# A gated delta rule in an encoder block: the w rows and the query rows share one product with the state, outputs become token rows, and the head norm runs by token tiles

## The chip, the cores and the metric

The kernel runs on one core of one Trainium2 chip. The metric is device time in microseconds (us), from the median of repeated executions. Lower is better. The core's engines run side by side and hand work to each other through semaphores: TensorE (PE in the profile, with PEld for its weight loads), VectorE (DVE), ScalarE (ACT), GpSimd (POOL) and SyncE (SP), which here issues most of the DMAs.

## What is computed

One layer of a bidirectional encoder over 1024 + 256 tokens with a model width of 1024. Two branches read the same projection: a gated delta rule, run forward and backward, and an attention. The change touches the delta rule's scan over chunks of 64 tokens, and the norm and gate of its output:

```python
def step(state, inp):                       # one chunk of 64 tokens, one head
    qd_i, aqk_i, u_i, w_i, kd_i, gl_i = inp
    v_new = u_i - einsum("bhck,bhkv->bhcv", w_i, state)
    o = einsum("bhck,bhkv->bhcv", qd_i, state) + einsum("bhcs,bhsv->bhcv", aqk_i, v_new)
    state = state * exp(gl_i)[..., None, None] + einsum("bhck,bhcv->bhkv", kd_i, v_new)
    return state, o
...
o_dn = rms_norm(o_fwd + o_bwd, dn_out_norm) * silu(dn_z)     # by head of 128 columns
y_dn = o_dn @ w_dn_branch
```

There are 8 value heads on 4 key heads, 128 wide; everything is float32.

## The kernel before

The program is a chain of phases: head (first norm), projection, the state passes (`phase_delta`), attention, and a tail that holds all products behind it.

**State passes.** The 1280 tokens are 10 tiles of 128 tokens, and each tile is two chunks (steps). A unit is one tile and one key head: two value heads forward and two backward, so four states, and 40 units of two steps each. The backward direction works on the mirrored tile and in the other half of it (`half_at`), so that in each step one direction uses partitions 0 to 63 and the other 64 to 127. The order of every engine is written out by hand. TensorE has five kinds of products, all float32:

- `w_rows` (L1181), once in a unit: four products of the full 128x128 array, whose result ScalarE copies to `nw` (L1240).
- `new_values` (L1147 and L1148): u and minus w times the state, accumulated into one bank. The results are 64 rows, so the two directions sit in the two column halves of the array.
- `from_state` (L1158): query times state, four products of the full array whose moving side is 64 wide. The state is the weight side and the result has value channels as rows.
- `from_values` (L1167 and L1170): the inner product of the chunk, added to the output, and the update of the state. Both contract over 64 tokens, so the two directions sit in the two row halves of the array; both give 128 rows.

VectorE copies the new values out (L1205) and updates the states (L1217). ScalarE copies the finished outputs to `st_ob` (L1247), three units deep, and SP stores each unit to `dn_o` in HBM in two DMAs (L1125). In the same queue SP issues, ahead of the first store, the inputs of tiles 1 and 2 and the first operands of the attention, and after every fourth unit the inputs of a tile three ahead. GpSimd prepares scaled operands one or more units ahead.

**Tail, attention branch.** Eight products (`tile_attn(j)`, L1673) of 8 steps (k) each, every step nine matmuls. Between them the delta output is normed, one head at a time over all 1280 tokens, with channels as rows: GpSimd loads both directions and the gate, adds (L1642), ScalarE squares, TensorE sums over the rows with a matrix of ones (`head_sums`, L1690, three chunks into two banks), ScalarE takes logarithm and exponential with a table load each (L1764, L1779, L1782), VectorE multiplies (L1927, L1932), GpSimd stores the head (L1635). The three chunks stand in TensorE's queue between two products. During the last product the heads come back as `x_lo` (L1605), ScalarE and VectorE split each into two parts, and `tile_branch(0)` consumes them step by step; the last head stays in SBUF.

Of the kernel before, what the change touches and what calls it, by code (L numbers as in the profile page):

```python
# [1060 lines left out]
def phase_delta(core, cols, first, src, dst, at_src):  # L1061
# [11 lines left out]
    with ExitStack() as c2:  # L1073
        t = lambda name, n, shape: sb(nc, c2, "st_" + name, [P, n] + shape)
        late = [state_inputs(nc, c2, f"st_in{z}") for z in range(1, DEPTH)]
        vb, kd, qd, nw = t("vb", RING, [4, P]), t("kd", RING, [4, P]), t("qd", RING, [4, P]), t("nw", RING, [4, P])
# [6 lines left out]
        half = lambda h: slice(CH * h, CH * h + CH)  # L1083
        ps_w = core.ps[0].rearrange("p (c t) -> p c t", c=4)
        ps_vn = [core.ps[1 + s][:, 0:2 * P].rearrange("p (h v) -> p h v", h=2) for s in range(2)]
        bank = lambda s, d: core.ps[3 + 2 * s + d]
        ps_o = [[bank(s, d)[:, 0:2 * CH].rearrange("p (h t) -> p h t", h=2) for d in range(2)] for s in range(2)]
        ps_s = [[bank(s, d)[:, 2 * CH:2 * CH + 2 * P].rearrange("p (h t) -> p h t", h=2) for d in range(2)] for s in range(2)]
# [12 lines left out]
        with nc.Block() as block:  # L1101
            @block.sync
            def _(e):
# [16 lines left out]
                for n in range(UNITS):  # L1120
                    it, g = divmod(n, QKH)
                    e.wait_ge(o_out[1], n + 1)
                    for d in range(2):
                        i = tile_at(it, d)
                        e.dma_start(dst[d, 2 * g:2 * g + 2, :, i * P:(i + 1) * P].rearrange("h p t -> p h t"),  # L1125
                                    ob[:, n % OUTS, 2 * d:2 * d + 2, :]).then_inc(stored[n % OUTS], 16)
                    if g == QKH - 1 and it + DEPTH < NT:
                        load(it + DEPTH)
                for r in range(OUTS):
                    e.wait_ge(stored[r], 32 * len(range(r, UNITS, OUTS)))  # L1130
# [3 lines left out]
            def _(e):  # L1134
                def new_values(n, step):
                    it, g = divmod(n, QKH)
                    e.wait_ge(S.w_out, n + 1)
                    if n >= 1:
                        e.wait_ge(vnew_ready[step], n)
# [4 lines left out]
                    for c in (0, 2, 1, 3):  # L1144
                        d, hd = divmod(c, 2)
                        h = half(half_at(step, d))
                        e.matmul(ps_vn[step][h, hd, :], u_b[it % DEPTH][:, d, 2 * g + hd, h], vb[:, n % RING, c, :], start=True, stop=False)  # L1147
                        ins = e.matmul(ps_vn[step][h, hd, :], nw[:, n % RING, c, h], state[:, g, c, :], start=False, stop=True)  # L1148
                    ins.then_inc(vn_full[step], 1)

                def from_state(n, step):
                    it, g = divmod(n, QKH)
                    if n >= 1:
                        e.wait_ge(o_out[step], n)
                        e.wait_ge(updated[step], n)
                    for c in range(4):
                        d, hd = divmod(c, 2)
                        e.matmul(ps_o[step][d][:, hd, :], state[:, g, c, :], qd[:, n % RING, c, half(half_at(step, d))],  # L1158
                                 start=(hd == 0), stop=False, skip_group_check=True)

                def from_values(n, step):
                    it, g = divmod(n, QKH)
                    e.wait_ge(vnew_ready[step], n + 1)
                    for hd in range(2):
                        for d in range(2):
                            h = half(half_at(step, d))
                            e.matmul(ps_o[step][d][:, hd, :], vnew[h, step, hd, :], aqk[it % DEPTH][h, d, 2 * g + hd, :], start=False, stop=True, skip_group_check=True)  # L1167
                        for d in range(2):
                            h = half(half_at(step, d))
                            ins = e.matmul(ps_s[step][d][:, hd, :], kd[h, n % RING, 2 * d + hd, :], vnew[h, step, hd, :], start=False, stop=True, skip_group_check=True)  # L1170
# [15 lines left out]
                for n in range(UNITS + 1):  # L1186
                    if n < UNITS:
                        new_values(n, 0)
                    if n + 1 < UNITS:
# [10 lines left out]
            def _(e):  # L1200
                def take_values(n, step):
# [3 lines left out]
                    e.tensor_copy(vnew[:, step], ps_vn[step]).then_inc(vnew_ready[step], 1)  # L1205
# [19 lines left out]
                for n in range(UNITS + 1):  # L1225
                    if n < UNITS:
                        inputs_of(e, n)
                        take_values(n, 0)
                        update(n, 0)
                    if n >= 1:  # L1230
                        take_values(n - 1, 1)
# [3 lines left out]
            def _(e):  # L1235
                def w_out(n):
# [3 lines left out]
                    e.activation(nw[:, n % RING], ps_w, ACT.Copy).then_inc(S.w_out, 1)  # L1240

                def output(n, step):
                    e.wait_ge(updated[step], n + 1)
                    if step == 0 and n >= OUTS:
                        e.wait_ge(stored[n % OUTS], 32 * (n // OUTS))
                    for d in range(2):
                        ins = e.activation(ob[:, n % OUTS, 2 * d:2 * d + 2, half(half_at(step, d))], ps_o[step][d], ACT.Copy)  # L1247
# [3 lines left out]
                for n in range(UNITS + 1):  # L1251
                    if n + 1 < UNITS:
                        w_out(n + 1)
                    if n < UNITS:
                        output(n, 0)
# [209 lines left out]
def tile_attn(j):  # L1465
    return j
# [670 lines left out]
```

## Time and profile before

| what | us |
|---|---|
| median of 3 runs | 3000.66 (2998.62 to 3002.49) |
| span of the profiled execution, first to last instruction | 2995.9 |
| TensorE busy in it | 2858.7 (95%) |
| VectorE, ScalarE, GpSimd busy in it | 1538.8, 924.2, 318.0 |

The profiled execution's own time is listed only as its span. It lies 4.8 us under the median of the timed runs, which holds what lies around a span and the spread of the runs. In the views, a row of a timeline gives the start, the busy time, the engine, the line, the operation, output<-inputs, shapes, the count, and in brackets the idle time before and what ended it. TensorE's float32 products appear as two records each (two passes), its other products here as one. In a form as `64*128 64x128` the first pair is the rows and columns of the array that are used, the second what streams through.

### The profile page before, as it was taken

What the parts mean: (1) busy time and instruction counts of PE and PEld (TensorE: products, weight loads), DVE (VectorE), ACT (ScalarE), POOL (GpSimd) and SP (SyncE); (2) the same over time, 40 slices, a digit from 0 to 9 for tenths busy, and PEclk for the clock granted to TensorE, in tenths of its full rate; (3) what the DMA queues carried; (4) which work ended last, traced back from release to release, by engine and by line L of the source; (5) the groups of instructions that cost most, each with busy time, mean ns of one, the idle gap of its engine ahead of it and who ended that gap; (6) DMA issues with size and microseconds to landing.
All of it is one profiled execution on the core that took longest, in us unless ns stands there. A gap on an engine that the chain in (4) does not pass through costs nothing. (4 is left out here: it accounts for less than half of the span.)

```text
span 2995.9 us, 40698 instructions
## 1 busy us (share of the span) xinstructions
PE 2858.7 (95%) x17223; PEld 2423.7 (81%) x17223; DVE 1538.8 (51%) x2164; ACT 924.2 (31%) x1244; POOL 318.0 (11%) x418
## 2 busy tenths in 40 slices
PE   6999999999987999899989999999999999999998
PEld 5878888878776999788877788888888888888787
DVE  4556638996783444577743442334434433434732
ACT  4674443124421222344434321411111111111321
POOL 0000110000005666000012001100000000000200
PEclk8999999999998999999999999999999999999999
DMA  6227975226648573211035531111111111111221
GB/s 200 62 85 179 238 223 153 82 64 214 155 155 248 161 203 98 73 36 36 19 124 211 195 126 50 37 36 36 36 42 36 36 42 36 36 36 30 65 55 51
DMA packets 304500, 299.65 MB, mean 100 GB/s; under 512 B 53478, under 2 KB 258864, under 8 KB 303552
## 3 DMA queue, kind: packets, MB, share of 16 engines
q1 hardware_dynamic: 297824, 261.47, 29.6%
q0 software_dynamic: 6496, 35.59, 3.4%
q8 instruction: 137, 2.24, 0.3%
q14 instruction: 43, 0.35, 0.0%
HBM read 205.67 MB, written 84.79 MB: 97 GB/s over the span
## 5 line engine op out<-in xcount | busy, mean ns | idle before, releaser
L176 ACT ACTIVATE w_hi<-w_stage 128x1024 fp32r<-128x1024 f32 x149 | 157.3, 1056 | 947.3 <-PE psum L1673 926.7
L1673 PE MATMUL psum<-x_hi,w_hi 128*128 128x512 f32 (+1 forms) x1536 | 386.2, 360 | 7.6 <-issue 4.8
L1673 PE MATMUL psum<-x_lo,w_hi 128*128 128x512 f32 (+1 forms) x1536 | 383.8, 358 | 0.0
L1673 PE MATMUL psum<-x_hi,w_lo 128*128 128x512 f32 (+1 forms) x1536 | 383.1, 358 | 0.0
L714 PE MATMUL psum<-u_hi,w_hi 128*128 128x512 f32 (+1 forms) x1272 | 341.5, 377 | 18.6 <-DVE w_lo L185 11.1
L1956 DVE TENSOR_TENSOR tail_h<-tail_h,psum 128x1280 f32<-128x1280 f32 x136 | 202.1, 1486 | 248.8 <-PE psum L1673 248.8
L714 PE MATMUL psum<-u_lo,w_hi 128*128 128x512 f32 (+1 forms) x1272 | 318.7, 359 | 0.0
L714 PE MATMUL psum<-u_hi,w_lo 128*128 128x512 f32 (+1 forms) x1272 | 317.7, 358 | 0.0
L1673 PEld LDWEIGHTS psum<-x_hi,w_hi 128*128 128x128 f32 x1536 | 256.1, 188 | 53.8 <-issue 7.9
L1673 PEld LDWEIGHTS psum<-x_lo,w_hi 128*128 128x128 f32 x1536 | 255.6, 188 | 45.5
L1673 PEld LDWEIGHTS psum<-x_hi,w_lo 128*128 128x128 f32 x1536 | 255.5, 188 | 45.5
L714 PEld LDWEIGHTS psum<-u_hi,w_hi 128*128 128x128 f32 x1272 | 215.8, 189 | 72.9 <-issue 26.6
L185 DVE TENSOR_TENSOR w_lo<-w_stage,w_hi 128x1024 fp32r<-128x1024 f32 x149 | 189.5, 1272 | 106.3 <-ACT w_hi L176 105.8
L714 PEld LDWEIGHTS psum<-u_lo,w_hi 128*128 128x128 f32 x1272 | 212.0, 189 | 37.7
L714 PEld LDWEIGHTS psum<-u_hi,w_lo 128*128 128x128 f32 x1272 | 211.9, 189 | 37.8
L1997 DVE SCALAR_TENSOR_TENSOR tail_g<-psum,tail_t 128x1280 f32<-128x1280 f32 x32 | 47.8, 1493 | 315.6 <-PE psum L1673 300.8
L1673 PE MATMUL psum<-tail_mid_hi,w_hi 128*128 128x512 f32 (+1 forms) x768 | 193.0, 359 | 4.1 <-DVE tail_h L1956 4.1
L1673 PE MATMUL psum<-tail_mid_lo,w_hi 128*128 128x512 f32 (+1 forms) x768 | 191.4, 357 | 0.0
L1673 PE MATMUL psum<-tail_mid_hi,w_lo 128*128 128x512 f32 (+1 forms) x768 | 191.1, 357 | 0.0
L1673 PEld LDWEIGHTS psum<-tail_mid_hi,w_hi 128*128 128x128 f32 x768 | 127.2, 188 | 30.8 <-issue 9.0
L864 DVE SCALAR_TENSOR_TENSOR pj_y<-psum,par,pj_y 128x1022 f32<-128x1022 f32 (+3 forms) x128 | 107.1, 878 | 87.0 <-ACT pj_y L725 85.3
L1673 PEld LDWEIGHTS psum<-tail_mid_hi,w_lo 128*128 128x128 f32 x768 | 127.3, 188 | 22.7
(229 smaller groups left out, 3904.5 us busy)
## 6 DMA issues: line engine op xcount, KB each, us to landing
w_stage<-in_w_in_dram SPq DMA_DIRECT2D x53, 512.0 KB, 5.3
w_stage<-in_w_up_dram SPq DMA_DIRECT2D x32, 512.0 KB, 4.2
w_stage<-in_w_down_dram SPq DMA_DIRECT2D x32, 512.0 KB, 3.6
dc_rows<-rows_gc_beta SPq DMA_DIRECT2D x40, 256.0 KB, 6.3
gates<-pj_out SPq DMA_DIRECT2D x16, 640.0 KB, 4.6
at_q_in<-at_qk SPq DMA_DIRECT2D x8, 1280.0 KB, 5.9
dn_o<-st_ob SPq DMA_DIRECT2D x80, 128.0 KB, 2.0
tail_g<-gates SPq DMA_DIRECT2D x16, 640.0 KB, 6.1
```

Source lines behind the costliest of these rows:

```text
L176: e.activation(self.hi[:, J % 2, :] if out is None else out, src, ACT.Copy).then_inc(self.high_done, 1)
L185: e.tensor_tensor(lo, src, hi.bitcast(F32), ALU.subtract).then_inc(self.split, 1)
L714: ins = e.matmul(acc_chunk(core, t % 2, c), w[:, k, :], xs[:, k, n0:n1], start=(k == 0 and n == 0), stop=(k == KT - 1 and n == 2))
L864: ins = e.scalar_tensor_tensor(y[:, n0:n1], acc[:, n0 + o:n1 + o], tap, y[:, n0:n1], ALU.mult, ALU.add)
L1673: ins = e.matmul(acc_chunk(core, t % 2, c), wt[:, k, cols], x(k)[:, n0:n1], start=(k == 0 and n == 0), stop=(k == n_k - 1 and n == 2))
L1956: e.tensor_tensor(hT[:, o, :], hT[:, o, :], acc_all(core, t % 2), ALU.add).then_inc(S.acc_free, 1)
L1997: e.scalar_tensor_tensor(relu, acc_all(core, t % 2), 0.0, tmp[:, :], ALU.max, ALU.mult).then_inc(S.acc_free, 1)
```

## The change

**State passes.** `st_qw` holds, for each state and each half of the tile, 64 columns of minus w and 64 columns of queries. `new_values` first issues the four u products (half of the columns each), then four products of the full array with the state on the moving side: 64 rows of the result are the new values, the other 64 the part of the output that comes from the state, now with tokens as rows. `from_state` is gone. In `from_values` the inner product of the chunk takes 64 rows to the other 64 rows of the same bank, so it uses a quarter of the array (64 rows, 64 columns); the update of the state keeps its form (64 rows, 128 columns). The result banks rotate in threes. VectorE's copy of the new values becomes two copies of 64 partitions. ScalarE copies the output as soon as the sums are there, before `w_out`, and the queue order on TensorE and VectorE is both `new_values` first. A unit is stored in four DMAs of 64 token rows.

**Tail.** The output is normed by tiles of 128 tokens with tokens as rows: GpSimd loads 128x1024 of each direction (the gate and the store in runs of 128 columns), adds, ScalarE squares, VectorE sums by head, ScalarE takes logarithm and exponential of 128x8, VectorE scales, TensorE turns four heads at a time into a bank (`turn_heads`, behind every fifth step of a product), VectorE multiplies by gain and gate, GpSimd stores. The calls stand at fixed steps of the products. All eight heads come back from HBM, once all ten tiles are stored.

```diff
-        vb, kd, qd, nw = t("vb", RING, [4, P]), t("kd", RING, [4, P]), t("qd", RING, [4, P]), t("nw", RING, [4, P])
+        vb, kd, qw = t("vb", RING, [4, P]), t("kd", RING, [4, P]), t("qw", RING, [4, 2, P])
...
+        values = [core.ps[i].rearrange("p (c v) -> p c v", c=4) for i in (1, 2, 7)]
...
-                    for c in (0, 2, 1, 3):
-                        d, hd = divmod(c, 2)
-                        h = half(half_at(step, d))
-                        e.matmul(ps_vn[step][h, hd, :], u_b[it % DEPTH][:, d, 2 * g + hd, h], vb[:, n % RING, c, :], start=True, stop=False)
-                        ins = e.matmul(ps_vn[step][h, hd, :], nw[:, n % RING, c, h], state[:, g, c, :], start=False, stop=True)
+                    for c in range(4):
+                        ins = e.matmul(ps_vo(n, step)[:, c, :], qw[:, n % RING, c, half_at(step, c // 2), :], state[:, g, c, :],
+                                       start=False, stop=False, skip_group_check=True)
                     ins.then_inc(vn_full[step], 1)
-
-                def from_state(n, step):
...
                     for hd in range(2):
                         for d in range(2):
-                            h = half(half_at(step, d))
-                            e.matmul(ps_o[step][d][:, hd, :], vnew[h, step, hd, :], aqk[it % DEPTH][h, d, 2 * g + hd, :], start=False, stop=True, skip_group_check=True)
+                            i = half_at(step, d)
+                            e.matmul(ps_vo(n, step)[half(1 - i), 2 * d + hd, :], aqk[it % DEPTH][half(i), d, 2 * g + hd, :], vnew[half(i), step, hd, :],
+                                     start=False, stop=True, skip_group_check=True)
...
                 for n in range(UNITS + 1):
                     if n < UNITS:
                         new_values(n, 0)
+                    if n >= 1:
+                        new_values(n - 1, 1)
+                    if n < UNITS:
+                        from_values(n, 0)
                     if n + 1 < UNITS:
                         w_rows(n + 1)
-                    if n < UNITS:
-                        from_state(n, 0)
-                        from_values(n, 0)
                     if n >= 1:
-                        new_values(n - 1, 1)
-                        from_state(n - 1, 1)
                         from_values(n - 1, 1)
...
                 w_out(0)
                 for n in range(UNITS + 1):
+                    if n < UNITS:
+                        output(n, 0)
                     if n + 1 < UNITS:
                         w_out(n + 1)
-                    if n < UNITS:
-                        output(n, 0)
...
+                def store_gated(i):
+                    for part in range(2):
+                        e.wait_ge(aux_free[part], i + 1)
+                    e.dma_start(d_og[:, :, own(i)].rearrange("n p t -> p n t"), by_head(b[i % 3])).then_inc(S.o_stored, 16)
+                    e.wait_ge(S.o_stored, 16 * i + 16)
...
+                for i in range(NT):
+                    if i == 1:
+                        load(2)
+                    e.wait_ge(o_landed[i % 3], 48 * (i // 3) + 48)
+                    e.tensor_tensor(a[i % 3], a[i % 3], b[i % 3], ALU.add).then_inc(S.added, 1)
+                    if i >= 1:
+                        store_gated(i - 1)
+                        if i + 2 < NT:
+                            load(i + 2)
+                store_gated(NT - 1)
...
+                def turn_heads(step):
+                    i, part = divmod(step - TURN_AT, TURN_EVERY)
+                    if not (0 <= i < NT and part < 2):
+                        return
+                    e.wait_ge(S.o_scaled, i + 1)
+                    aux_is_free(e, 2 * i + part)
+                    for h in range(HEADS):
+                        ins = e.transpose(aux(2 * i + part)[:, own(h)], a[i % 3][:, own(HEADS * part + h)], ct["ident"])
+                    ins.then_inc(S.aux_full, 1)
...
+                    for i in range(NT):
+                        if step == turn_step(i) - 4:
+                            sum_heads(i)
+                        if step == turn_step(i) - 2:
+                            scale_heads(i)
+                        for part_ in range(2):
+                            if step == turn_step(i) + part_ + 1:
+                                gate_heads(i, part_)
```

TensorE's queue in the state passes, before: the end of `new_values` of the second step of a unit, its `from_state` and `from_values`, and the start of the next unit (`st_vb` scaled values, `u_b` the inverse, `st_nw` minus w, `st_qd` queries, `aqk` the inner product, `st_kd` keys).

```order
L1147 MATMUL psum<-st_vb,first_u_b 64x128
L1148 MATMUL psum<-st_state,st_nw 64x128
L1158 MATMUL psum<-st_qd,st_state 128x64 x4
L1167 MATMUL psum<-first_aqk,st_vnew 128x64 x2
L1170 MATMUL psum<-st_vnew,st_kd 128x128 x2
L1167 MATMUL psum<-first_aqk,st_vnew 128x64 x2
L1170 MATMUL psum<-st_vnew,st_kd 128x128 x2
L1147 MATMUL psum<-st_vb,first_u_b 64x128
```

The same place now, from the start of one turn of the loop to `w_rows` (L1189); `st_qw` holds minus w and queries.

```order
L1154 MATMUL psum<-st_vb,first_u_b 64x128 x4
L1162 MATMUL psum<-st_state,st_qw 128x128 x4
L1154 MATMUL psum<-st_vb,first_u_b 64x128 x4
L1162 MATMUL psum<-st_state,st_qw 128x128 x4
L1174 MATMUL psum<-st_vnew,first_aqk 64x128 x2
L1178 MATMUL psum<-st_vnew,st_kd 128x128 x2
L1174 MATMUL psum<-st_vnew,first_aqk 64x128 x2
L1178 MATMUL psum<-st_vnew,st_kd 128x128 x2
L1189 MATMUL psum<-first_u_b,st_knb 128x128 x4
```

The row of L1158 is gone, u and w products stand apart, and L1174 has 64 result rows where L1167 had 128.

VectorE's queue in the tail, before: the result of an attention product, the split of a weight tile, and the two multiplications of one head.

```order
L1923 TENSOR_TENSOR tail_merged<-psum,tail_g 128x1280
L185 TENSOR_TENSOR w_lo<-w_stage,w_hi 128x1024
L1927 SCALAR_TENSOR_TENSOR tail_h<-tail_h,par,tail_t 128x1280
L1932 TENSOR_TENSOR tail_h<-tail_h 128x1280
L1923 TENSOR_TENSOR tail_merged<-psum,tail_g 128x1280
```

The same queue now, around the second and third token tile (L1953 sums by head, L1957 scales, L1962 gates one half of the heads).

```order
L1962 SCALAR_TENSOR_TENSOR tail_h<-psum,par,tail_h 128x512
L1953 TENSOR_REDUCE tail_s<-tail_h 128x8
L1962 SCALAR_TENSOR_TENSOR tail_h<-psum,par,tail_h 128x512
L1947 TENSOR_TENSOR tail_merged<-psum,tail_g 128x1280
L185 TENSOR_TENSOR w_lo<-w_stage,w_hi 128x1024
L1957 TENSOR_TENSOR tail_h<-tail_h,tail_s 128x1024
L1962 SCALAR_TENSOR_TENSOR tail_h<-psum,par,tail_h 128x512
L1953 TENSOR_REDUCE tail_s<-tail_h 128x8
```

The sum of the next tile (L1953) now stands between the two gates (L1962) of a tile.

## Rows read from the trace of the kernel before

**Rows 1.** The page's first line: span and instructions.

```profile
span 2995.9 us, 40698 instructions
```

**Rows 2.** Timeline of PE, one unit of the state passes: start, busy us, line.

```profile
1053.83 0.45 PE L1147 MATMUL psum<-st_vb,st_in_u_b 128*64 128x128 f32 x4
1054.10 0.40 PE L1148 MATMUL psum<-st_state,st_nw 128*64 128x128 f32 x4
1054.32 0.44 PE L1147 MATMUL psum<-st_vb,st_in_u_b 128*64 128x128 f32 x4
...
1054.90 1.16 PE L1181 MATMUL psum<-st_in_u_b,st_knb 128*128 128x128 f32 x8
1055.90 1.00 PE L1158 MATMUL psum<-st_qd,st_state 128*128 128x64 f32 x8
1056.83 0.44 PE L1167 MATMUL psum<-st_in_aqk,st_vnew 64*128 64x64 f32 x4
...
1057.92 0.45 PE L1147 MATMUL psum<-st_vb,st_in_u_b 128*64 128x128 f32 x4
...
1061.12 0.45 PE L1147 MATMUL psum<-st_vb,st_in_u_b 128*64 128x128 f32 x4
```

**Rows 3.** Timeline of PEld (weight loads) in the same unit.

```profile
1055.79 0.97 PEld L1158 LDWEIGHTS psum<-st_qd,st_state 128*128 128x128 f32 x8
```

**Rows 4.** Timelines of ACT and PE near the start of the state passes.

```profile
950.25 0.79 ACT L1247 ACTIVATE st_ob<-psum 128x128 f32<-128x128 f32 x4 [14.83 <-DMA dn_o<-st_ob]
950.89 0.63 ACT L1240 ACTIVATE st_nw<-psum 128x512 f32<-128x512 f32 x1
...
950.75 1.54 PE L1158 MATMUL psum<-st_qd,st_state 128*128 128x64 f32 x6 [8.66 <-ACT st_ob L1247]
```

**Rows 5.** Timelines of SP's queue and of ACT behind a tile's loads.

```profile
1031.83 17.32 SPq L1125 DMA_DIRECT2D dn_o<-st_ob  x8
...
1037.96 0.45 ACT L1247 ACTIVATE st_ob<-psum 128x128 f32<-128x128 f32 x2 [3.16 <-DMA dn_o<-st_ob]
```

**Rows 6.** The instructions of L1205: count, then ns min/median/max.

```profile
L1205 DVE COPY st_vnew<-psum x80: 424/425/426, 913.9 to 1214.6; 128x256 f32<-128x256 f32 x80
```

**Rows 7.** Chain that ended last, attention products of the tail: start, us, what.

```profile
1574.55 14.06 PE psum L1673 x72
...
1592.53 14.06 PE psum L1673 x72
```

**Rows 8.** Timeline of PE: first attention product, last step of the first branch product.

```profile
1534.56 0.81 PE L1673 MATMUL psum<-x_hi,w_hi 128*128 128x512 f32 x3 [0.96 <-PEq L1312]
...
1695.81 0.85 PE L1673 MATMUL psum<-x_hi,w_hi 128*128 128x512 f32 x3 [0.51 <-DVE x_lo L1938]
```

**Rows 9.** Timeline of POOL in the tail: an add, a store, the next loads.

```profile
1546.65 2.94 POOL L1642 TENSOR_TENSOR tail_h<-tail_h 128x1280 f32<-128x1280 f32 x1 [8.45 <-DMA tail_h<-z_silu]
...
1563.12 0.57 POOL L1635 DMA_DIRECT2D dn_gated<-tail_h  x1 [8.01 <-DVE tail_h L1932]
1566.66 1.05 POOL L1631 DMA_DIRECT2D tail_h<-dn_o  x2 [2.97 <-DMA dn_gated<-tail_h]
```

**Rows 10.** Costliest groups by line: busy us, mean ns of one, then idle time before.

```profile
L176 ACT ACTIVATE w_hi<-w_stage 128x1024 fp32r<-128x1024 f32 x149 | 157.3, 1056 | 947.3 <-PE psum L1673 926.7
...
L1391 DVE TENSOR_REDUCE at_stats<-psum 128x1 f32<-128x1024 f32 (+1 forms) x80 | 84.4, 1055 | 7.5 <-PE psum L1349 7.5
...
L1764 ACT ACT_TABLE_LOAD x10 | 12.8, 1283 | 0.2
```

**Rows 11.** Timeline of PE: four transposes between two matmuls near the end.

```profile
2795.17 0.60 PE L1722 MATMUL psum<-tri,tail_p 128*128 128x128 f32 x4
...
2795.52 0.83 PE L1673 MATMUL psum<-tail_mid_hi,w_hi 128*128 128x512 f32 x3
```

**Rows 12.** The DMAs of L630 (GpSimd's queue): issue ns, and landing.

```profile
L630 POOL DMA_DIRECT2D dn_u<-solve_work x8: 644/721/815, 887.4 to 891.8; - x8
...
DMA to landing us min/median/max: 3.5/3.8/3.9
```

More of the change, by code:

```diff
@@ L1083, in phase_delta, with ps_vo @@
         half = lambda h: slice(CH * h, CH * h + CH)
+        own_d = lambda d: slice(2 * d, 2 * d + 2)
         ps_w = core.ps[0].rearrange("p (c t) -> p c t", c=4)
[L1085 to L1088, printed above, removed]
+        ps_s = [[core.ps[3 + 2 * s + d][:, 0:2 * P].rearrange("p (h t) -> p h t", h=2) for d in range(2)] for s in range(2)]
+        values = [core.ps[i].rearrange("p (c v) -> p c v", c=4) for i in (1, 2, 7)]
+        def ps_vo(n, step):
+            turn = 2 * n + 2 if step else max(2 * n - 1, 0)
+            return values[turn % 3]
         def tile_at(it, d):
@@ L1134, in _, with values_free @@
             def _(e):
+                def values_free(n, step):
+                    if step == 1 and n >= 1:
+                        e.wait_ge(o_out[0], n + 1)
+                    elif step == 0 and n == 2:
+                        e.wait_ge(o_out[0], 1)
+                    elif step == 0 and n >= 3:
+                        e.wait_ge(o_out[1], n - 2)
                 def new_values(n, step):
                     it, g = divmod(n, QKH)
+                    values_free(n, step)
+                    for hd in range(2):
+                        for d in range(2):
+                            h = half(half_at(step, d))
+                            e.matmul(ps_vo(n, step)[h, 2 * d + hd, :], u_b[it % DEPTH][:, d, 2 * g + hd, h], vb[:, n % RING, 2 * d + hd, :],
+                                     start=(hd == 0), stop=False, skip_group_check=True)
                     e.wait_ge(S.w_out, n + 1)
-                    if n >= 1:
-                        e.wait_ge(vnew_ready[step], n)
                     if step == 1:
@@ L1204, in take_values @@
                         e.wait_ge(s_full[step], n)
-                    e.tensor_copy(vnew[:, step], ps_vn[step]).then_inc(vnew_ready[step], 1)
+                    for d in range(2):
+                        h = half(half_at(step, d))
+                        ins = e.tensor_copy(vnew[h, step], ps_vo(n, step)[h, own_d(d), :])
+                    ins.then_inc(vnew_ready[step], 1)
                 def update(n, step):
@@ L1692, in _ @@
                 for j in range(KT):
[L1693 to L1697 removed]
+                    tile(tile_attn(j), j, KT, full, xh, xl, used=(j == KT - 1), after=turn_heads)
                 for j in range(KT):
```

193 lines of the change are left out of this document (89 added, 104 removed).

## The prediction

> **What bounds the kernel now.** I read first the page's head and its chain of work, then the timelines of the two places that the change touches. The span is 2995.9 us [rows 1], 4.8 us under the median of the timed runs; I make the sum as differences and add them to the median, 3000.7. TensorE is the limit nearly everywhere, so each place is read as what stands in TensorE's queue and what it waits for there.
>
> State passes: in the steady part a unit takes 1061.12 - 1053.83 = 7.29 us, and TensorE has no gap that another engine ends [rows 2]. The reader should see how it is filled. A pass is one record's slot. Two matmuls in the two halves of the array give a new start every 0.22 us, 1054.10 to 1054.32 [rows 2], so a slot of a pair is 0.11; eight full-array weight loads start within 1054.90 to 1055.79 [rows 2, 3], again 0.11 each. A unit has 24 full-array slots (w_rows 8, from_state 16), 16 of column halves and 16 of row halves: 56 x 0.111 = 6.2 us. The other 1.07 us stands where the form of the array changes, six times a unit: new_values takes 1.07 us for eight slots of 0.11 (0.19 over), from_values 1057.92 - 1056.83 = 1.09 (0.21 over), and w_rows with from_state 1.93 for sixteen (0.15 over) [rows 2]. So one change of form costs 0.18 us, 0.15 to 0.21. It is seen where only columns change (L1148 to L1181), where only rows do (L1158 to L1167) and where both do.
>
> Tail: an attention product is 14.06 us of matmuls, but starts 17.98 us after the one before it [rows 7]; the 3.9 us between are the head sums with ScalarE's table load and logarithm in their way. From the first attention product to the end of the first branch product is 1534.56 to 1695.81 and one step of 14.06 / 8 = 1.76 us [rows 7, 8], so 163.0 us, of which nine products are 126.5.
>
> **The state passes after the change.** Removed: from_state, 16 slots. Added: the w part of new_values grows from 8 half-array slots to 16 full-array slots. Left are 24 full slots, 8 of column halves (u) and 16 in from_values: 48 x 0.111 = 5.3 us, 0.9 less. But the diff splits the forms. new_values is now column halves, then full; from_values is quarter (64 rows, 64 columns), row halves, quarter, row halves, because the inner product goes to the other 64 result rows. Counted along the new order a unit has 13 changes of form instead of 6. At 0.177 each: 5.35 + 13 x 0.177 = 7.65 us, 0.36 more than 7.29. The step from a quarter to a row half is not in the trace; its nearest row is the change of columns alone, L1148 to L1181, which is paid. The bounds are thus nothing (a rival below) and 0.21. With 0.15 for all 13 the unit is as long as before, with 0.19 it is 7.82. A skill page bears on this place: the Trainium skill, "TensorEngine Tiling (Array Packing)", section "Key Properties", says that a change of the tiling mode, not of the tile alone, drains TensorE. The row of L1148 to L1181 agrees, at 0.15 to 0.19 us; by that rule all 13 are paid.
>
> VectorE's two copies of 64 partitions for one cost at most another 0.43 us a step [rows 6]; they lie under the other step's new_values, 1.3 us and more. ScalarE's larger copies lie under from_values and w_rows. Neither ends later than TensorE's turn; without that cover the second copy would cost 0.9 us a unit.
>
> Near the start of the passes TensorE stood for 8.66 us, because ScalarE waited until 950.25 for the first store, which stands in SP's queue behind the loads of two tiles and of the attention [rows 4]. That moment is set by transfers and stays. What stands there differs: before, TensorE had already done new_values and w_rows of the next turn and went on at 950.75 [rows 4]. Now the output comes ahead of w_out in ScalarE's queue, so new_values waits for output 0.8 and copy 0.6 [rows 4] and starts at about 951.7, with a whole turn ahead of it. That is 0.9 us later and new_values and w_rows (1.07 + 0.9 us) less done: +2.8 us. What units before that moment gain or lose is swallowed; 36 units count: 36 x 0.36 = 13 us (0 to 19). Later stores wait 6.1 us behind a tile's loads [rows 5], and ScalarE's wait there now sits ahead of w_out; with the longer unit that stays inside the turn (0 to 1 us at each of 7 tiles). Four stores for two cost SP issue time that nobody waits for. State passes: **+16 us** (3 to 29).
>
> **The tail after the change.** Gone are all head sums and their waits, 163.0 - 126.5 = 36.5 us with what stands at the end. Added on TensorE: 20 groups of four transposes, 0.35 us until the next matmul starts [rows 11], 0.42 with the refill of the queue: 8.4 us. The rest is waits for a new ring of work. Read from the queues: the second gate of tile i stands behind the sum of tile i + 1 on VectorE; the store waits for both gates; on GpSimd the loads of tile i + 3 and then the add of tile i + 2 stand behind the store's landing; the square and sum of that tile follow, and let the next gate go. One turn of that ring is store, three load issues, add, square, sum, gate:
> - store: 0.57 + 2.97 = 3.54 us before, 640 KB in 128 rows [rows 9]. Now 512 KB in 1024 runs of 512 bytes. GpSimd's nearest transfer in short runs is L630, 128 KB in 512 runs of 256 bytes: 0.72 to issue and 3.8 to land [rows 12], longer than a five times larger one in long rows. Bounds 3.5 and 5.6 us: what L630 takes, and half as much again for twice the runs and four times the bytes. I take 4.5, between both.
> - loads 1.05 for two [rows 9] and the gate's in 1024 runs, 0.5 to 0.9: 1.8. Add 2.94 x 0.8 = 2.35 [rows 9]. Square 1.06, sum 1.06 [rows 10], gate 0.7 (half of such a row and its start). Six hand-overs, 0.3.
>
> That is 11.8 us a tile (10.6 to 13.1). TensorE's own way between two turns is five steps and two groups, 5 x 1.76 + 0.84 = 9.6. So it waits 2.2 us at eight tiles, 17 us, and some 2 more where a weight split and the result of a product stand in between: 19 (10 to 28). The first tile cannot be ready in time: add, square, two table loads of 1.28, sum and scale end at about 1554, TensorE is there at 1534.56 + 9 x 1.76 = 1550.4 [rows 8 to 10]: 4 us. At the end eight heads of 640 KB come back instead of seven, the last after the last product; I put 3 us of waiting there (before: 0.5 [rows 8]). Sum: 126.5 + 8.4 + 19 + 4 + 3 = 161 us, **-2 us** (-12 to +9).
>
> For the store a page has another price: the Trainium skill, "DMA: Bandwidth & Descriptors", section "Anatomy of one DMA", gives about 2.0 us and bytes over 436 GB/s, with little for many descriptors. By it the store of 512 KB takes 3.2 us, an estimate, and the tail goes as in the quick ring below. The long store agrees with it (640 KB, 3.54 us [rows 9]); for short runs the trace does not: 128 KB would take 2.3 us, an estimate from that page, and 3.8 was measured [rows 12].
>
> Sum: 3000.7 + 16 - 2 = **3015 us**.
>
> **Rivals.**
> - Free quarters. If the step between a quarter and row halves of the same rows costs nothing, 7 changes are left: 5.35 + 7 x 0.177 = 6.59, 0.70 less than now, -25 us over 36 units. Part comes back: the store's slot [rows 5] is wanted two turns after the loads, so 1.4 us earlier, and the output stands earlier in its turn; some 2 us at 7 tiles, +14. With +3 at the start and -2 in the tail: 2990. For it: no such pair is in the trace. Against: a change of columns alone is paid. It decides if a unit is under 7.2 us.
> - Quick ring. If GpSimd's store and loads in short runs cost what the long ones did, the ring is 10.6 us and the tail gives 12: 3005. For it: [rows 9]; against: [rows 12].
> - Slow ring. With 5.6 us for a store the ring is 13.1 and the tail costs 8 to 9: 3026.
> - Quarters in turn. The two inner products of a pair come from two row halves and now write one bank; before they wrote two. If they run one after the other, each of four pairs a unit takes 0.22 us more, 36 x 0.88 = 32: 3047. For it no row speaks; the column halves of L1147 already share a bank. The Trainium skill, "TensorEngine Tiling (Array Packing)", "Gotcha 1: PSUM Pressure", says that different row tiles cannot use one PSUM bank at the same time; no run here shows that for quarters of different columns.
>
> **How the numbers follow.** Forecast 3015: 0.64. Free quarters 2990: 0.12. Quick ring 3005: 0.12. Slow ring 3026: 0.07. Quarters in turn 3047: 0.05. The range 2992 to 3031 leaves out the last, half of the free quarters and the ends of the forecast's bounds, together under 0.2. A measurement of this kernel can tell about 0.2% (6 us) from no change. Faster than 2994.7: most of the free quarters and the forecast's lowest end, 0.12. Within 6 us: most of the quick ring, the low side of the forecast, 0.22. Slower: 0.66.
>
> **What would show it.** A unit of 7.6 us with short gaps at every row of L1174 and L1178 shows the changes of form; one under 7.2 the free quarters; pairs of L1174 that start 0.2 us apart the last rival. TensorE's stand near the start should grow from 8.7 to about 12 us. In the tail, waits of 2 us for the scale (L1957) at most turns, a store of 4.5 us on GpSimd, and 161 us from the first attention product to the end of the first branch product. The forecast fails above all if quarter and row half do not count as two forms, or if ring and TensorE's way are equally long.

## The result, and the profile after

| kernel | median, us | ratio to before, 95% interval |
|---|---|---|
| before | 2999.64 (2996.69 to 3002.49) | 1 |
| after | 3016.83 (3014.07 to 3017.68) | 1.0059 (1.0046 to 1.0071) |

The change costs 17.2 us, clear of the spread of the runs (the kernel before has one run more here than in its table ahead). The measured time lies inside the stated range and 1.8 us above the forecast of 3015, but two terms of the forecast were off in opposite directions, and only experiments showed what one of them is made of.

The profiled span is now 3015.9 us against 2995.9 [rows 1]:

```profile
span 3015.9 us, 39682 instructions
```

**State passes.** Timeline of PE, one unit of the kernel after (start, busy us, line, form, count), to be laid beside [rows 2]:

```profile
1053.76 0.66 PE L1154 MATMUL psum<-st_vb,st_in_u_b 128*64 128x128 f32 x8
1054.35 1.16 PE L1162 MATMUL psum<-st_state,st_qw 128*128 128x128 f32 x8
...
1057.11 0.43 PE L1174 MATMUL psum<-st_vnew,st_in_aqk 64*64 64x128 f32 x4
1057.48 0.49 PE L1178 MATMUL psum<-st_vnew,st_kd 64*128 64x128 f32 x4
1057.90 0.44 PE L1174 MATMUL psum<-st_vnew,st_in_aqk 64*64 64x128 f32 x4
1058.26 0.49 PE L1178 MATMUL psum<-st_vnew,st_kd 64*128 64x128 f32 x4
1058.69 1.16 PE L1189 MATMUL psum<-st_in_u_b,st_knb 128*128 128x128 f32 x8
...
1061.35 0.66 PE L1154 MATMUL psum<-st_vb,st_in_u_b 128*64 128x128 f32 x8
```

A unit takes 1061.35 - 1053.76 = 7.59 us, 0.30 more than before, although it holds eight slots fewer. The reader should look at starts, not at busy times: a group of four records (two slots of 0.11 us) is followed by the next form 0.37 us later after L1174 and 0.42 us later after L1178. From each line to the next the form changes, and no other idle time is seen.

Near the start TensorE now stands for 9.51 us (8.66 before, [rows 4]), and ScalarE's row there still ends with a store. Timelines of ACT and PE:

```profile
952.03 0.77 ACT L1261 ACTIVATE st_ob<-psum 64x256 f32<-64x256 f32 x2 [15.57 <-DMA dn_o<-st_ob]
952.70 0.58 ACT L1253 ACTIVATE st_qw<-psum 128x512 f32<-128x512 f32 x1
...
953.34 2.07 PE L1162 MATMUL psum<-st_state,st_qw 128*128 128x128 f32 x8 [9.51 <-ACT st_qw L1253]
```

The passes last from the first w_rows to the first product of the attention. Timelines of PE, the kernel after first, then the kernel before:

```profile
911.88 2.05 PE L1189 MATMUL psum<-first_u_b,st_knb 128*128 128x128 f32 x8 [19.47 <-POOL st_qw L1291]
...
1238.58 5.39 PE L1364 MATMUL psum<-at_kT,at_q_in 128*128 128x512 f32 x12 [5.65 <-PEq L130]
```

```profile
909.13 2.05 PE L1181 MATMUL psum<-first_u_b,st_knb 128*128 128x128 f32 x8 [19.72 <-POOL st_qd L1276]
...
1222.43 5.03 PE L1349 MATMUL psum<-at_kT,at_q_in 128*128 128x512 f32 x12 [5.01 <-PEq L130]
```

That is 326.7 us against 313.3: **+13.4**. The first moment is 2.75 us later in this profile; in the profiles of the experiments it lies anywhere from 908.7 to 911.8, whatever the edit, so I count it as no part of the change.

**Tail.** The first attention product and the last step of the first branch product, which answer to [rows 8]:

```profile
1551.11 0.82 PE L1702 MATMUL psum<-x_hi,w_hi 128*128 128x512 f32 x3 [0.96 <-PEq L1327]
...
1716.17 0.85 PE L1702 MATMUL psum<-x_hi,w_hi 128*128 128x512 f32 x3 [0.77 <-DVE x_lo L1968]
```

With one step of 1.76 us that is 166.8 us against 163.0: **+3.8**. The waits of TensorE for VectorE's scaled tile (L1957), 20.3 us in eight; five of them, with the transposes behind each:

```profile
1571.55 1.12 PE L1720 MATMUL psum<-tri,tail_h 128*128 128x128 f32 x4 [4.37 <-DVE tail_h L1957]
1593.57 0.65 PE L1720 MATMUL psum<-tri,tail_h 128*128 128x128 f32 x4 [0.97 <-DVE tail_h L1957]
...
1618.38 1.12 PE L1720 MATMUL psum<-tri,tail_h 128*128 128x128 f32 x4 [4.89 <-DVE tail_h L1957]
1631.14 0.66 PE L1720 MATMUL psum<-tri,tail_h 128*128 128x128 f32 x4 [0.93 <-DVE tail_h L1957]
1643.29 1.11 PE L1720 MATMUL psum<-tri,tail_h 128*128 128x128 f32 x4 [2.28 <-DVE tail_h L1957]
```

The second number matters as much as the wait: the same four transposes take 0.65 us behind waits of 0.9 us and 1.12 behind waits of 2.3 and more. The clock that TensorE was granted says why (1.00 is the level of 2.4 GHz, 0.50 that of 1.2 GHz). Windows of the tail (bounds, width, busy us of PE, PEld, DVE, ACT and POOL, then PEclk, DMA share, GB/s): one between two long waits, then the stretch behind each of the five waits of 2.28 us and more (4.37, 4.89, 2.28, 2.46 and 4.24 us):

```profile
1622.60:1643.00 20.40, 17.48 (x94) 14.54 (x92) 9.17 (x9) 9.41 (x13) 9.17 (x8) 1.00 0.72 235
```

```profile
1571.55:1574.86 3.31, 3.31 (x11) 2.92 (x12) 3.31 (x4) 1.46 (x2) 0.00 (x0) 0.50 0.27 80
1618.38:1622.64 4.26, 4.25 (x14) 3.68 (x15) 0.75 (x1) 0.00 (x0) 1.56 (x3) 0.50 0.45 125
1643.29:1646.54 3.25, 3.25 (x11) 2.86 (x12) 0.75 (x1) 0.00 (x0) 0.57 (x2) 0.50 0.58 166
1657.12:1660.19 3.07, 3.07 (x11) 2.68 (x12) 0.75 (x1) 0.00 (x0) 0.30 (x1) 0.50 1.10 370
1672.64:1677.26 4.62, 4.62 (x16) 4.04 (x17) 3.14 (x3) 0.00 (x0) 2.76 (x1) 0.50 0.41 118
```

Together that is 18.5 us of work at half the clock.

GpSimd's queue over one turn of the ring, to be laid beside [rows 9]:

```profile
1577.27 0.92 POOL L1661 DMA_DIRECT2D dn_gated<-tail_h  x1 [6.86 <-DVE tail_h L1962]
1581.42 1.10 POOL L1656 DMA_DIRECT2D tail_h<-dn_o  x2 [3.23 <-DMA dn_gated<-tail_h]
1582.51 0.91 POOL L1656 DMA_DIRECT2D tail_h<-z_silu  x1
1583.43 2.41 POOL L1670 TENSOR_TENSOR tail_h<-tail_h 128x1024 f32<-128x1024 f32 x1
1589.42 0.92 POOL L1661 DMA_DIRECT2D dn_gated<-tail_h  x1 [3.57 <-DVE tail_h L1962]
```

Store to store is 12.15 us here, of which 4.15 are the store and its landing and 2.0 the loads' issue; the seven turns that hold loads take 12.1 to 14.9 us.

### The profile page after: what moved, and what is told of

Its sections match the earlier page's. It is cut to its first block and busy times, and to the rows that moved or that the text cites. A ratio compares the mean times of both kernels' runs of the same rounds, so it can differ in the third digit from the quotient of the medians.

```text
span 3015.9 us, 39682 instructions
## 1 busy us (share of the span) xinstructions
PE 2868.5 (95%) x16615; PEld 2393.4 (79%) x16615; DVE 1587.0 (53%) x2268; ACT 935.0 (31%) x1240; POOL 331.2 (11%) x429
## 5 line engine op out<-in xcount | busy, mean ns | idle before, releaser
L1702 PE MATMUL psum<-x_hi,w_hi 128*128 128x512 f32 (+1 forms) x1536 | 389.4, 362 | 7.8 <-issue 4.7
L1702 PE MATMUL psum<-x_lo,w_hi 128*128 128x512 f32 (+1 forms) x1536 | 386.4, 360 | 0.0
L1702 PE MATMUL psum<-x_hi,w_lo 128*128 128x512 f32 (+1 forms) x1536 | 384.5, 359 | 0.0
L1702 PEld LDWEIGHTS psum<-x_hi,w_hi 128*128 128x128 f32 x1536 | 257.4, 190 | 53.4 <-issue 7.8
L1702 PEld LDWEIGHTS psum<-x_lo,w_hi 128*128 128x128 f32 x1536 | 257.4, 190 | 46.2
L1702 PEld LDWEIGHTS psum<-x_hi,w_lo 128*128 128x128 f32 x1536 | 256.7, 189 | 45.9
L714 PEld LDWEIGHTS psum<-u_hi,w_hi 128*128 128x128 f32 x1272 | 216.4, 190 | 73.3 <-issue 26.6
L1702 PE MATMUL psum<-tail_mid_hi,w_hi 128*128 128x512 f32 (+1 forms) x768 | 192.8, 359 | 4.5 <-DVE tail_h L1986 4.5
L1702 PE MATMUL psum<-tail_mid_lo,w_hi 128*128 128x512 f32 (+1 forms) x768 | 191.4, 358 | 0.0
L1702 PE MATMUL psum<-tail_mid_hi,w_lo 128*128 128x512 f32 (+1 forms) x768 | 191.3, 357 | 0.0
L1702 PEld LDWEIGHTS psum<-tail_mid_hi,w_hi 128*128 128x128 f32 x768 | 126.4, 188 | 31.5 <-issue 9.3
L1702 PEld LDWEIGHTS psum<-tail_mid_lo,w_hi 128*128 128x128 f32 x768 | 126.6, 188 | 23.4
```

What stands on the lines that cost most here:

```text
L714: ins = e.matmul(acc_chunk(core, t % 2, c), w[:, k, :], xs[:, k, n0:n1], start=(k == 0 and n == 0), stop=(k == KT - 1 and n == 2))
L1702: ins = e.matmul(acc_chunk(core, t % 2, c), wt[:, k, cols], x(k)[:, n0:n1], start=(k == 0 and n == 0), stop=(k == n_k - 1 and n == 2))
```

## The experiments

**1. The price of a change of form, on the kernel before.** The four products of `from_state` are split in two pairs, each in front of its own half of `from_values`.

```diff
-                    for c in range(4): e.matmul(ps_o[...], state[:, g, c, :], qd[...], ...)
+                    from_state_of(n, step, 0)
 ...  # from_values
+                        if hd == 1:
+                            from_state_of(n, step, 1)
```

> The kernel before, with the four output products from the state split in two pairs, each in front of its own half of the products on the new values: the same products, 10 changes of array form in a unit instead of 6, nothing else moved. Theory (0.18 us for a change): 4 x 0.177 x 36 = 25 us more than the kernel before, about 3025 us, and up to 10 us more where the pair that no longer stands ahead of the new values leaves TensorE waiting for their copy. Rival (changes of array form cost nothing; the kernel after lost time by its order and its copies): 2999 to 3010, and only what is seen as waiting.

Measured: 3025.6 us, ratio 1.0092 (1.0075 to 1.0109), so 25.5 us more. Two starts of w_rows on PE in this kernel, one unit apart:

```profile
1051.82 1.16 PE L1187 MATMUL psum<-st_in_u_b,st_knb 128*128 128x128 f32 x8
...
1059.80 1.16 PE L1187 MATMUL psum<-st_in_u_b,st_knb 128*128 128x128 f32 x8
```

7.98 us against 7.29: 0.69 for four changes, 0.17 each, with no wait in a steady unit. Over 36 to 40 units that is 25 to 28 us; TensorE's wait near the start, 3.3 us here instead of 8.7, takes some of it back. The theory holds, the rival falls.

**2. Fewer changes of form, on the kernel after.** First only the products on the new values are grouped (9 changes instead of 13):

```diff
                             e.matmul(ps_vo(n, step)[half(1 - i), 2 * d + hd, :], aqk[...], vnew[...], ...)
-                        for d in range(2):
+                    for hd in range(2):
+                        for d in range(2):
                             ins = e.matmul(ps_s[step][d][:, hd, :], kd[...], vnew[...], ...)
```

> The kernel after, with the eight products on the new values of a step put in two groups instead of four: first the four quarter products into the outputs, then the four row-half products into the state sums. Same products, 9 changes of array form in a unit instead of 13. Theory (every change of array form costs about 0.18 us on TensorE, and that is what the state passes lost): a unit goes from 7.59 to about 6.9 us, 36 units give 25 us back, less what the stores of the outputs take again: about 2990 to 2998 us against 3016.8 of the kernel after. Rival (the unit is set by the chain product, copy, product, state update on VectorE and ScalarE, which the change lengthened): the unit stays at 7.5 or more and the time within 3 us of 3016.8.

Measured: 3017.6 us, 1.006 (1.0048 to 1.0072). The time did not move. By its number the rival won; the rows say something else. Two starts of w_rows on PE, then PE's waits for the copied w rows in this kernel and, last, in the kernel after (us in total, times, longest):

```profile
1055.80 1.16 PE L1190 MATMUL psum<-st_in_u_b,st_knb 128*128 128x128 f32 x8
...
1062.70 1.16 PE L1190 MATMUL psum<-st_in_u_b,st_knb 128*128 128x128 f32 x8
```

```profile
PE psum L1162 <- ACT st_qw L1254: 30.0, 8, 11.9
```

```profile
PE psum L1162 <- ACT st_qw L1253: 11.3, 4, 9.5
```

The unit did come down, to 6.90 us, and then TensorE waited at every fourth unit. Behind six of these eight waits, of 2.1 us and more, the granted clock was at 0.50 for a while; behind the two of 1.4 us it stayed at 1.00 (an expectation below says "after each wait", which is too much). The second version also groups what stands ahead of the new values (6 changes; each branch is put on one line here):

```diff
-                    if n < UNITS: new_values(n, 0)
-                    if n >= 1:    new_values(n - 1, 1)
-                    if n < UNITS: from_values(n, 0)
+                    if n < UNITS: u_values(n, 0)
+                    if n >= 1:    u_values(n - 1, 1)
+                    if n < UNITS: from_state(n, 0)
+                    if n >= 1:    from_state(n - 1, 1)
                     if n + 1 < UNITS: w_rows(n + 1)
+                    if n < UNITS: from_values(n, 0)
                     if n >= 1:    from_values(n - 1, 1)
```

> As the grouped version, and the products before the new values are grouped too: the u products of both steps one after the other, then the products of both steps with the state, then those of the next unit's w rows, all of which use the whole array; 6 changes of array form in a unit, as many as the kernel before had. Same products as the kernel after. Theory (0.18 us for a change): a unit of about 6.4 us, 7 x 0.177 x 36 = 45 us less than the kernel after, of which transfers of inputs and outputs may take up to 15 us again: 2972 to 2987 us, faster than the kernel before. Rival (the order of the turns was chosen to hide the copies, and grouping uncovers them): TensorE waits for the new values or the updated state and the time stays above 3005 us.

Measured: 3012.6 us, 1.0040 (1.0028 to 1.0052): 4 us of the expected 30 to 45. The time is on the rival's side, but its waits are not there: TensorE waits once for new values, 0.9 us, and 39.2 us in eight for ScalarE's copies of outputs (L1269). The unit is 6.36 us, and the gain is seen to go. Timelines of SP's queue, ACT and PE at one tile's loads:

```profile
1023.86 0.59 SPq L1044 DMA_DIRECT2D st_in_k<-dn_qk  x1
...
1030.42 6.49 SPq L1058 DMA_DIRECT2D st_in_u_b<-dn_u  x4
1036.95 11.28 SPq L1130 DMA_DIRECT2D dn_o<-st_ob  x12
...
1043.93 0.77 ACT L1269 ACTIVATE st_ob<-psum 64x256 f32<-64x256 f32 x2 [10.01 <-DMA dn_o<-st_ob]
...
1044.75 1.12 PE L1154 MATMUL psum<-st_vb,first_u_b 128*64 128x128 f32 x8 [4.70 <-ACT st_ob L1269]
1045.80 3.78 PE L1165 MATMUL psum<-st_state,st_qw 128*128 128x128 f32 x16
```

SP issues the 14 loads of a tile from 1023.86 to 1036.95, and no store of an output can pass them. Three units are soon full, ScalarE stands for 10.0 us at the fourth, TensorE for 4.7. Then the same sixteen matmuls that take 2.05 us elsewhere take 3.78: the granted clock from 1044.7 to 1051.0 is 0.51.

**3. Six slots for the outputs instead of three,** on the kernel after, on both grouped versions and on the kernel before (such a slot is room for one unit's outputs in `st_ob`, not a pass on TensorE):

```diff
-    UNITS, LOADS, RING, OUTS, DEPTH = NT * QKH, 14, 4, 3, 3
+    UNITS, LOADS, RING, OUTS, DEPTH = NT * QKH, 14, 4, 6, 3
```

> The kernel after, with six slots for the outputs of a unit (st_ob) instead of three; nothing else. A control for the runs with grouped products: in the kernel after ScalarE waits 58 us in 8 for a slot whose stores have not landed, but TensorE is at work nearly all that time (it waits 11.3 us in 4, of which the start of the loop takes 9.5). Theory (TensorE's own work sets the unit, 7.59 us): within 3 us of the kernel after, 3013 to 3018 us. Rival (the slots already cost the kernel after part of its 16 us in the state passes): 8 us or more below it, under 3009.

> Grouped products on the new values (9 changes of array form in a unit) with six slots for the outputs. With three slots the unit had come down to 6.9 us as expected, but the time had not moved: TensorE waited 30 us in 8 instead of 11 in 4 for work that stands behind an output whose slot was not free, and ran at a lower clock after each wait. Theory (both true: a change of form costs 0.18 us, and the slots gave the gain back): the waits go and the 25 us come, 2988 to 2996 us. Rival (the transfers as a whole are the bound, and slots only move the wait to the inputs): 3008 to 3017.

> The version with six changes of array form in a unit, with six slots for the outputs. Theory (0.18 us for a change, and slots that no longer hold it up): units of 6.36 us without the 3.4 to 4.7 us waits, (7.59 - 6.36) x 36 = 44 us below the kernel after: 2969 to 2980 us. Rival (transfers as a whole are the bound): TensorE waits for the loads of a tile instead, and the time stays at 2995 or above.

> The kernel before, with six slots for the outputs of a unit instead of three; nothing else. Six slots took 12.7 us from the kernel after, where the wait of 9.5 us early in the state passes and the low clock behind it went. Theory (that wait is for an output slot in both kernels, 8.7 us in the kernel before, so it is no loss of the change): 10 to 12 us below the kernel before, 2988 to 2990 us, and the kernels before and after with six slots lie 13 to 16 us apart, of which 36 x 0.30 = 11 us are the longer units. Rival (the four stores instead of two made the slots a cost of the change): the kernel before gains under 4 us, 2996 or above, and the kernels with six slots lie within 8 us of each other.

| kernel, six slots | unit, us | median, us | ratio to before, 95% interval |
|---|---|---|---|
| after (13 changes) | 7.59 | 3004.1 | 1.0014 (1.0006 to 1.0023) |
| grouped (9 changes) | 6.90 | 2977.5 | 0.9927 (0.9914 to 0.9939) |
| grouped (6 changes) | 6.36 | 2954.5 | 0.9848 (0.9835 to 0.9862) |
| before (6 changes, 8 slots of 0.11 more) | 7.29 | 2987.2 | 0.9962 (0.9948 to 0.9975) |

My theory for the first of them fell and its rival held: 12.7 us came back. I had set the long wait near the start apart from the slots; it is a wait for a slot. The window from 930 to 960, the kernel after first, then with six slots:

```profile
930.00:960.00 30.00, 20.49 (x179) 15.54 (x176) 9.86 (x31) 4.51 (x12) 12.73 (x22) 0.83 0.80 245
```

```profile
930.00:960.00 30.00, 30.00 (x288) 22.59 (x287) 15.09 (x48) 8.45 (x20) 19.02 (x33) 1.00 0.86 259
```

The 9.5 us wait is gone, and with it the stretch at the lower clock. The kernel before gains 10.5 us by the same edit, so this wait is common to both kernels and most of it is no loss of the change. Not quite all: with six slots the passes take 314.0 us (910.98 to 1225.01) in the kernel after and 304.1 (910.85 to 1214.97) in the kernel before, so 9.9 of the 13.4 us are left and 3.5 were a matter of slots.

With the slots out of the way the grouping pays: 26.6 us for four changes fewer (25 expected) and 49.6 for seven (44 expected), now that all 40 units count (40 x 0.69 = 27.6, 40 x 1.23 = 49.2). The theories hold, but both times lie below their ranges, by 10.5 and 14.5 us: the ranges were counted from the kernel after with three slots, without the 12.7 us of the slots themselves. The starts of two units in the last but one row of the table:

```profile
1054.03 1.06 PE L1193 MATMUL psum<-st_in_u_b,st_knb 128*128 128x128 f32 x8
...
1060.39 1.06 PE L1193 MATMUL psum<-first_u_b,st_knb 128*128 128x128 f32 x8
```

At six changes on both sides the merged product itself is worth 7.29 - 6.36 = 0.93 us a unit, as the prediction's eight slots of 0.111 have it (0.89). The two kernels of this case with six slots lie 16.9 us apart by their medians (3004.1 and 2987.2) and 15.6 by their ratios; with three it was 17.2 and 17.7. Six slots alone thus do not make the change worth while.

**4. The ring in the tail.** On GpSimd the landing of a store is awaited one tile later, and the loads are issued ahead of the store, for one tile ahead instead of two:

```diff
 # store_gated
-                    e.wait_ge(S.o_stored, 16 * i + 16)
 # the loop over tiles, ahead of the add of tile i
-                    if i == 1:
-                        load(2)
 # behind the add of tile i >= 1
-                        store_gated(i - 1)
-                        if i + 2 < NT:
-                            load(i + 2)
+                        if i >= 2:
+                            e.wait_ge(S.o_stored, 16 * (i - 1))
+                        if i + 1 < NT:
+                            load(i + 1)
+                        store_gated(i - 1)
...
```

> The kernel after, with another order on GpSimd's queue in the tail alone: it no longer stands still until a gated token tile's store has landed; the landing is awaited one tile later, just before the load that overwrites the buffer, and that load is issued ahead of the next store. Theory (the ring store, landing, loads, add of 12.15 us on GpSimd against 9 to 10 us between turns on TensorE makes the waits of 20.3 us and these make the clock fall, for another 8 to 10 us): all but the first waits go, the granted clock stays at 1.00 and the tail loses 18 to 25 us: 2992 to 2999 us. Rival (the waits are made by the squares, sums and roots on ScalarE and VectorE): under 5 us, 3012 to 3017. Rival (the clock falls because of the transposes themselves, not because of the waits): the waits go but the low stretches stay, about 12 us, 3005.

Measured: 3003.2 us, 1.0009 (1.0000 to 1.0017), so 13.6 us less than the kernel after, not 18 to 25. TensorE's waits in the tail, then its rows at both ends of the tail, GpSimd's queue late in it, and the time to landing of the ten stores here and, last, in the kernel after:

```profile
PE psum L1720 <- DVE tail_h L1957: 10.2, 4, 4.3
```

```profile
1552.99 0.82 PE L1702 MATMUL psum<-x_hi,w_hi 128*128 128x512 f32 x3 [0.96 <-PEq L1327]
...
1701.57 0.85 PE L1702 MATMUL psum<-x_hi,w_hi 128*128 128x512 f32 x3 [0.71 <-DVE x_lo L1968]
```

```profile
1644.05 0.91 POOL L1661 DMA_DIRECT2D dn_gated<-tail_h  x1 [4.13 <-DVE tail_h L1962]
...
1652.18 1.12 POOL L1656 DMA_DIRECT2D tail_h<-dn_o  x2 [4.47 <-DMA dn_gated<-tail_h]
```

```profile
DMA to landing us min/median/max: 3.8/4.6/7.8
```

```profile
DMA to landing us min/median/max: 3.8/3.9/5.8
```

Half of the waits are gone. But a store is now in flight beside the loads of the ring and takes up to 7.8 us (1644.05 to 1652), the loads of the last tile wait for that one, and TensorE waits 4.1 us at the last turn. Which of the transfers beside it holds it up was not separated. The tail from the first attention product to the end of the first branch product is 150.3 us, 16.5 less than in the kernel after; the total fell by less because in this profile the state passes, which the edit does not touch, took 332.0 us instead of 326.7.

Nine products (126.5), the transposes (8.4, the forecast's price) and the waits (10.2 and 0.7) leave 4.5; in the kernel after 126.5, 8.4, 20.3 and 0.8 leave 10.8. The clock went with the waits: it is granted at 0.50 for 6.8 us of work here (1573.32 to 1576.66 and 1668.82 to 1672.23, behind the waits of 4.26 and 4.11 us) and for 18.5 there. By the price of work at that clock (three matmuls of L1702 start 1.07 us apart instead of 0.59) nearly half of it is lost, about 3 and 9 us. So it is the waits that bring the low clock, not the transposes, which are the same; that the time comes near the 3005 of the rival is chance. That ScalarE or VectorE set the waits that are gone is refuted: only GpSimd's order was changed.

**5. All together:** six changes, six slots and the later wait.

> Six changes of array form in a unit, six output slots, and GpSimd's queue in the tail with the store's landing awaited one tile later. Theory (the two stages have nothing to do with each other, so the gains add): 44 us and 14 us below the kernel after, 2955 to 2966 us, faster than the kernel before by 1.1 to 1.5%. Rival (the tail's gain was of the noise or depends on the stage before): no more than 5 us below the version with six changes and six slots alone.

Measured: **2938.2 us** (2936.7 to 2939.1), 0.9795 (0.9781 to 0.9808). That is 62 us faster than the kernel before and 79 faster than the kernel after, and below the expected 2955 to 2966, which again left out the 12.7 us of the slots. The gains add: the later wait gives 16.3 us on top of the version without it, and gave 16.5 in the tail of experiment 4.

## Why the prediction was right, and where it was not

- **The form's price: right.** 0.177 us for a change and 0.111 for a slot gave 7.65 (7.63 by exact working, as 48 x 0.111 is 5.33 and not 5.35); the unit is 7.59. The same two numbers give 7.99, 6.92 and 6.39 for the kernels with 56 slots and 10 changes, 48 and 9, 48 and 6; measured are 7.98, 6.90 and 6.36. Each edit of the order alone (0.69 for four, 0.69 for four, 0.54 for three) puts a change at 0.17 to 0.18 on average.
- **Free quarters and quarters in turn: both fell.** L1178 follows L1174 at 0.37 - 0.22 = 0.15 us over the two slots, and taking such changes out gave 0.17 each (experiment 2). Four matmuls of L1174 with their change take 0.37 us; one after the other they would need 0.44 and the change. That quarters of different rows and columns may share a bank is thus shown here, against what the Trainium skill, "TensorEngine Tiling (Array Packing)", "Gotcha 1: PSUM Pressure", lets one expect.
- **The state passes, +16: too high by 2.6.** 36 x 0.30 = 10.8 for the units instead of 13, and 2.6 for all else. The wait grew by 0.85 us, not to 12: the output and the copy stand in the way as forecast (952.03 to 953.34), but the store landed earlier, 40.2 us behind the first w_rows and not 41.1. The three other waits for the copied w rows (11.3 - 9.5 = 1.8 us) stand behind loads of tiles, where the sum had put nothing and only the range up to 1 us a tile. How the rest splits between TensorE's shorter lead and the ends of the passes was not taken apart. The forecast also read [rows 5] as stores that wait 6.1 us behind a tile's loads; that is the time from the first store's issue to the free slot, and before it the loads hold SP for 11.8 us (1020.01 to 1031.83 in the kernel before). What it left out of its rivals is that the long wait is a matter of slots. It called that moment "set by transfers", which is so with three slots; it did not see that the loads would hold up any faster version (experiment 2) and that three more slots remove the wait in either kernel.
- **Copies on VectorE and ScalarE, four stores for two: right.** No wait of TensorE on them in a steady unit.
- **The ring: right in its parts.** Store 4.15 us for 4.5, loads 2.0 for 1.8, add 2.41 for 2.35, the whole 12.15 for 11.8 in the turn shown. TensorE's waits are 15.9 us behind the first for 19, 4.4 at the first for 4, 0.8 at the end for 3: in sum 21.1 for 26.
- **The tail, -2: the failed step is the sum that prices a wait at its length.** After 21.1 us of waits for 26 the tail should have been 156.0; it is 166.8. Of the remaining 10.8 us, about 9 are matmuls and transposes at the lower clock behind the waits (nearly half of the 18.5 us in the five windows shown above), a term that the forecast had put at nothing; the other 2 us were not traced to a cause. The Trainium skill, "TensorE: Matmul & The Clock Gate", section "HAM oscillation — how this bites in real kernels", tells of this pattern: work that waits for transfers between short stretches starts each stretch at the lower clock. The trace agrees for the waits of 2.28 to 4.89 us and not for those of 0.19 to 0.97; in the kernel before, of two waits of 2.1 us in the tail one was followed by the lower clock (1550.94) and the other was not (1675.28). The prediction should have carried that term; the restart at the lower clock stood in the kernel before, too, in the 1.54 us of [rows 4] for six matmuls (eight take 1.00 in [rows 2]; the granted clock from 950.75 to 957.10 was 0.50).
- **The total.** 16 - 2 = 14 was forecast, 13.4 + 3.8 = 17.2 came, with two misses of 2.6 and 5.8 us against each other. That the total is closer than its larger part is luck.

## What to carry to other kernels

Count changes of array form along TensorE's order as you count slots: merging two products saved 0.93 us a unit and splitting the order cost 1.23, so sort the order by form, across steps if need be. Once a stage is made shorter, look at once at what shares an issue queue with its outputs: here 25 us of gain went unseen until three more output slots let a burst of loads pass. And price TensorE's waits, of the size met here (2.3 to 4.9 us), with the slow stretch behind them, here about half of their length again (9 us for 18).

## What the runs showed of the hardware that was not expected

- A wait can cost more than its length: behind five waits of 18.2 us in the tail 18.5 us of work ran at the lower level of 1.2 GHz and lost about 9, and behind two waits of 8.4 us (experiment 4) 6.8 us of work lost about 3.
- A change of form costs 0.17 to 0.18 us on average in every order tried here; the single places of the steady unit lie between 0.15 (L1174 to L1178) and 0.20 (behind L1178).
- Two quarters of the array on different rows and columns wrote one bank side by side: four matmuls of L1174 and the change behind them take 0.37 us, and in turn the four alone would need 0.44.
- A store of 512 KB in runs of 512 bytes landed 3.8 us after its issue where little else moved (130 GB/s in all, nearly all its own), and up to 7.8 us after it where 220 GB/s moved (experiment 4).
